# Diffusion trunk layer on one core: filler matmuls at the start, a new order of the opening steps, one weight's low part on GpSimd, pooling edges ahead, one tile's transposes in second banks

**Profiler page.** How to read it: one execution, slowest core, us unless ns; L and a number is a source line. 1 busy time by engine, 2 the same in 40 slices (tenths; PEclk the granted TensorE clock), 3 DMA queues, 4 the chain that set the end, 5 groups by cost and what they waited for, 6 DMA issues and landing times.

```text
span 771.7 us, 12568 instructions
## 1 busy us (share of the span) xinstructions
PE 749.2 (97%) x4760; PEld 676.8 (88%) x4760; DVE 486.8 (63%) x784; ACT 282.2 (37%) x496; POOL 76.5 (10%) x119
## 2 busy tenths in 40 slices
PE   4999999999899999999999999999999999999997
PEld 2689999889788878999999999999999988778785
DVE  3743566877866798565455555555555667866754
ACT  5633422122133377433232232332322424336443
POOL 4240024122113501000000000000000000000000
PEclk9999999999999999999999999999999999999999
DMA  8963119684597431232212222122122246653662
GB/s 302 360 184 113 55 38 266 134 198 133 170 302 273 145 97 32 62 103 83 82 55 81 82 77 82 59 82 82 54 82 82 64 165 209 205 174 113 217 215 85
DMA packets 98813, 104.07 MB, mean 135 GB/s; under 512 B 6919, under 2 KB 79783, under 8 KB 98647
## 3 DMA queue, kind: packets, MB, share of 16 engines
q1 hardware_dynamic: 93287, 91.64, 37.9%
q0 software_dynamic: 3632, 10.20, 5.0%
q10 hardware_dynamic: 1856, 1.71, 0.8%
HBM read 100.75 MB, written 2.80 MB: 134 GB/s over the span
## 4 chain that ended last, share of the span: by engine, by line
PE 86%; DVE 7%; ACT 3%; issue 2%; DMA 1%; SPq 0%; DVEq 0%; POOL 0%; ACTq 0%; POOLq 0%
PE PAIR L1886 48%; PE PAIR L2101 24%; PE PAIR L1905 4%; PE PAIR L1875 3%; PE PAIR L1816 1%; DMA POSC<-in_pos_col_dram 1%; DVE WLO L1261 1%; PE PAIR L1829 1%; DVE T L1680 1%; ACT WHI L997 1%; PE PAIR L1957 1%; ACT JUNK L1139 1%; PE PAIR L2057 1%; DVE XE L1491 0%; PE PAIR L1846 0%
## 5 line engine op out<-in xcount | busy, mean ns | idle before, releaser
L1886 PE MATMUL PAIR<-Hhi,WHI 128*128 128x320 f32 x904 | 212.8, 311 | 1.0 <-DVE HT L1716 0.7
L1886 PE MATMUL PAIR<-Hlo,WHI 128*128 128x320 f32 x904 | 210.6, 309 | 0.0
L1886 PE MATMUL PAIR<-Hhi,WLO 128*128 128x320 f32 x904 | 210.5, 309 | 0.0
L1886 PEld LDWEIGHTS PAIR<-Hhi,WHI 128*128 128x128 f32 x904 | 152.3, 188 | 3.9 <-DVE MODROW L1304 1.7
L1886 PEld LDWEIGHTS PAIR<-Hlo,WHI 128*128 128x128 f32 x904 | 152.7, 188 | 0.0
L1886 PEld LDWEIGHTS PAIR<-Hhi,WLO 128*128 128x128 f32 x904 | 152.2, 188 | 0.0
L1261 DVE TENSOR_TENSOR WLO<-RAW,WHI 128x1024 fp32r<-128x1024 f32 (+1 forms) x69 | 83.9, 1224 | 32.1 <-ACT WHI L997 30.2
L1194 ACT ACTIVATE UP<-PAIR 128x128 f32<-128x128 f32 x132 | 36.5, 350 | 146.9 <-PE PAIR L1886 146.9
L1745 DVE TENSOR_SCALAR CV<-UP,FW 128x642 f32<-128x642 f32 x44 | 24.4, 555 | 99.1 <-ACT UP L1194 99.1
L1749 DVE SCALAR_TENSOR_TENSOR CV<-UP,FW,CV 128x642 f32<-128x642 f32 x88 | 78.1, 888 | 11.1 <-DVE CV L1745 1.4
L997 ACT ACTIVATE WHI<-RAW 128x1024 fp32r<-128x1024 f32 (+1 forms) x69 | 71.8, 1049 | 13.5 <-DMA RAW<-in_w_in_dram 10.9
(11 more groups left out here) (276 smaller groups left out, 899.5 us busy)
## 6 DMA issues: line engine op xcount, KB each, us to landing
RAW<-in_ffn_up_dram SPq DMA_DIRECT2D x44, 512.0 KB, 3.6
RAW<-in_ffn_down_dram SPq DMA_DIRECT2D x44, 512.0 KB, 3.3
RAW<-in_w_in_dram SPq DMA_DIRECT2D x20, 512.0 KB, 7.0
RAW<-in_ada_w_dram SPq DMA_DIRECT2D x20, 512.0 KB, 4.4
WLOA<-in_ada_w_dram SPq DMA_DIRECT2D x16, 512.0 KB, 5.6
HALL<-in_ada_w_dram SPq DMA_DIRECT2D x10, 512.0 KB, 10.6
RAW<-in_w_out_dram SPq DMA_DIRECT2D x10, 512.0 KB, 7.3
X<-in_x_sample_dram POOLq DMA_DIRECT2D x4, 512.0 KB, 6.9
```

The costliest lines, as they stand in the source:

```text
L1886: last = pe.matmul(t[:, 512 * half:512 * half + HALF], w[:, n_or_slot, cols(k)], h[:, k, HALF * half:HALF * half + HALF], start=(k == 0 an ...
```

**Timings so far.**

| | before |
|---|---|
| median of 3 runs | 775.59 us |
| profiled execution, its own time | 773.74 us |
| its span | 771.7 us, mean granted TensorE clock 0.997 |
| TensorE busy | 749.2 us (97%) |
| VectorE busy | 486.8 us (63%) |
| ScalarE busy | 282.2 us (37%) |
| GpSimd busy | 76.5 us (10%) |
| TensorE idle ahead of the position matmuls (L1932), for a DMA | 5.6 us |
| idle ahead of the first transposes (L1957), for VectorE's XN | 5.1 us in 3 waits |
| idle ahead of the pooling matmuls (L2078), for VectorE's SA | 2.3 us in 2 waits |
| idle ahead of L1886, for HT; and L1829, for a DMA | 0.7 and 0.7 us |

**Reference program.**

```python
mod = silu(cond) @ ada_w + ada_b                   # 1024 -> 6 x 1024
sh1, sc1, gt1, sh2, sc2, gt2 = mod                 # x_sample has had a grid position added
h = rms_norm(x, g0) * (1 + sc1) + sh1
z = h @ w_in                                       # q,k,v,o,gates,gu,gv,pz,cb,cc,cx
y_a = sigmoid(o) * bi_mlstm(q, k, v, gates)        # chunkwise, both directions
y_b = gu * (W_s @ gv)
y_c = (window_mean_{2,4,8,16}(pz) - pz) @ pool_w * scale
y_d = cb * conv3(cc * cx)
x = x + gt1 * rms_norm(concat(y_a..y_d) @ w_out, g1)
h = rms_norm(x, g2) * (1 + sc2) + sh2
a = conv3(h @ ffn_up)                              # 1024 -> 2 x 2816
x = x + gt2 * rms_norm((silu(gate) * val) @ ffn_down, g3)
```

**Patch.** Three groups of identity matmuls, which nothing reads (`lead`), stand ahead of the position matmuls and of the first two groups of transposes. In the opening list `ar` 8 moves behind `fa` 0 (and 9 to 11 by one place likewise), `fb` 3 moves ahead of `fc` 0, and `ar` 14 and 15 stand in a row. The low part of unit 16, the first weight tile's, is made by GpSimd. `pool_edges` runs ahead of `prep` instead of inside `cx`, and at `cx` the low part of the next weight is made behind the step. The transposes of token tile 3 go to the second banks of pairs 0 and 1 instead of pair 2.

```diff
-HEAD_STEPS = [("pos", 0), ("xp", 1), ("xs", 0), ("xp", 2), ("xs", 1), ("xt", 0), ("xp", 3), ...
+HEAD_STEPS = [("lead", 6), ("pos", 0), ("lead", 8), ("xp", 1), ("xs", 0), ("xp", 2), ("xs", 1), ("xt", 0), ("lead", 14),
...
-              ("rows", 1), ("mod", 0), ("warm", 8), ("ar", 8), ("fa", 0), ("ar", 9), ("fa", 1), ("ar", 10), ("fb", 0),
-              ("ar", 11), ("fb", 1), ("ad", 2), ("split", 3), ("fa", 2), ("fb", 2), ("ar", 12), ("fa", 3), ("ar", 13),
-              ("rows", 2), ("fc", 0), ("ar", 14), ("fc", 1), ("ar", 15), ("ad", 3), ("fb", 3), ("rows", 3), ("mod", 1),
-              ("fc", 2), ("fc", 3)]
+              ("ar", 6), ("ar", 7), ("ad", 1), ("warm", 3), ("rows", 1), ("mod", 0), ("warm", 8), ("fa", 0), ("ar", 8),
+              ("fa", 1), ("ar", 9), ("fb", 0), ("ar", 10), ("fb", 1), ("ar", 11), ("ad", 2), ("split", 3), ("fa", 2),
+              ("fb", 2), ("fa", 3), ("fb", 3), ("ar", 12), ("fc", 0), ("ar", 13), ("rows", 2), ("fc", 1), ("ar", 14),
+              ("ar", 15), ("ad", 3), ("fc", 2), ("rows", 3), ("mod", 1), ("fc", 3)]
...
+EDGES_AT = {ROUNDS.index(("cx", j)): j for j in range(2)}
...
-OUT_PAIR = {... ("out", "tr", 3): 2, ...
+OUT_PAIR = {... ("out", "tr", 3): 0, ...
...
+        def turned(g, t, k):
+
+            return PAIR[k // 4][:, 512 + P * (k % 4):640 + P * (k % 4)] if g == 3 else t[:, cols(k)]
... GpSimd
+            pool.wait_ge(release[0][0], release[0][1])
+            pool.wait_ge(hi_split, splits_to[HEAD_UNITS + 1])
+            pool.tensor_tensor(lo_place(HEAD_UNITS)[:, 0:D], raw_at(HEAD_UNITS), hi_place(HEAD_UNITS)[:, 0:D].bitcast(F32),
+                               ALU.subtract).then_inc(lo_split, 1)
             pool.wait_ge(area_in[HEAD_UNITS - 1], 16)
... VectorE
-                    if not is_split(u):
+                    if not is_split(u) or u == HEAD_UNITS:
                         continue
+                    if u == HEAD_UNITS + 1:
+                        dve.wait_ge(lo_split, 1)
...
                     g, d = MUNITS[n]
 
+                    if n and n - 1 in EDGES_AT:
+                        pool_edges(EDGES_AT[n - 1])
...
                 elif kind == "cx":
 
-                    pool_edges(n)
...
-                if s[0] == "ht":
+                if s[0] in ("ht", "cx"):
                     mix(s)
                     split_to(goal[at_])
                     continue
... TensorE
+                elif kind == "lead":
+                    pe.wait_ge(pool_made, 8)
+                    for i in range(n):
+                        pe.matmul(PAIR[3][:, 4 * P:5 * P], IDENT[:, :], IDENT[:, :], start=True, stop=True)
...
-                        last = pe.transpose(t[:, cols(k)], XN2[:, g % 2, cols(k)], IDENT[:, :])
+                        last = pe.transpose(turned(g, t, k), XN2[:, g % 2, cols(k)], IDENT[:, :])
...
-                    pe.wait_ge(drained[s[1]], USE[("up", s[1])][2])
+                    pe.wait_ge(drained[s[1]], USE[("up", s[1])][2] if s[1] else USE[("out", "tr", 2)][3])
...
             pe.wait_ge(n_lo, TILES)
+            pe.wait_ge(drained[0], USE[("up", 0)][2])
```

More of the change, by code:

```diff
@@ L57 @@
 AW = TOK + 2
-HEAD_STEPS = [("pos", 0), ("xp", 1), ("xs", 0), ("xp", 2), ("xs", 1), ("xt", 0), ("xp", 3), ("xs", 2), ("xt", 1), ("ar", 0),
[6 rows of a table removed]
+HEAD_STEPS = [("lead", 6), ("pos", 0), ("lead", 8), ("xp", 1), ("xs", 0), ("xp", 2), ("xs", 1), ("xt", 0), ("lead", 14),
[6 rows of a table added]
 HEAD_STEPS += [(kind, k) for k in range(4, 8) for kind in ("fa", "fb", "fc")]
@@ L147 @@
                            ("tr", 4), ("uh", 2), ("hi", 4), ("lo", 3), ("uh", 3), ("lo", 4)])
-OUT_PAIR = {("out", "tr", 0): 0, ("out", "tr", 1): 1, ("out", "tr", 2): 0, ("out", "tr", 3): 2, ("out", "tr", 4): 3,
+OUT_PAIR = {("out", "tr", 0): 0, ("out", "tr", 1): 1, ("out", "tr", 2): 0, ("out", "tr", 3): 0, ("out", "tr", 4): 3,
             ("out", "ht", 1): 3, ("out", "p2", 5): 3, ("down", "p2", 10): 3, ("down", "p2", 11): 3}
@@ L220, in plan_pairs @@
     for at_, s in enumerate(PLAN):
-        if s[0] in ("prep", "B", "C", "xs", "pos", "mod", "split", "xp", "ar", "warm", "fa", "fb", "fc"):
+        if s[0] in ("prep", "B", "C", "xs", "pos", "mod", "split", "xp", "ar", "warm", "lead", "fa", "fb", "fc"):
             continue
@@ L1166, in _ @@
                     for k in range(KC // 2):
-                        last = scaled_copy(HT2[:, g % 2, k, :], t[:, cols(k)], 1, int(g > 0), k)
+                        last = scaled_copy(HT2[:, g % 2, k, :], turned(g, t, k), 1, int(g > 0), k)
                     last.then_inc(drained[USE[("out",) + s][0]], 1)
@@ L1715, in _ @@
                     for k in range(KC // 2, KC):
-                        last = dve.tensor_scalar(HT2[:, g % 2, k, :], t[:, cols(k)], AMOD[:, 1, int(g > 0), k:k + 1],
+                        last = dve.tensor_scalar(HT2[:, g % 2, k, :], turned(g, t, k), AMOD[:, 1, int(g > 0), k:k + 1],
                                                  MODC[:, 24 + k, int(g > 0):int(g > 0) + 1], ALU.mult, ALU.add)
```

**After the run.** The edit cost 1.5% of the run time.

The changed kernel took 787.89 us (median of 4 runs, 785.44 to 789.98), the kernel before 776.43 us in the same set (4 runs, 775.03 to 777.91). The ratio is 1.0146, 95% interval 1.0109 to 1.0183: slower by some 11.4 us.

The account below looks back on a forecast made before the run. TensorE, busy 97% of the span, was taken as the bound, so only its idle and slow stretches could be won: 3.3 + 0.3 + 1.8 + 0.7 = 6.1 us off 775.59, so 769.5 us, range 767.0 to 772.8.

Parts of the forecast that it names:

- late weights: Strongest way to the other side: low part and prep so late that the next weight tile waits over 2 us; about 777 us.
- The second pooling: TensorE's 1.97 us wait for VectorE's multiply into SA plus 1.6 us of slow clock goes; 3.6 us, taken as 3.3.
- The first pooling: The same reordering at the first pooling was to give 0.3 us more.
- GpSimd's part: In the opening, GpSimd's work was to free VectorE early; no size of its own, within the opening's 1.8 us.
- GpSimd is slow: Opening, part of the way to about 777 us: GpSimd's slow subtraction delays fa 0; its half-width add takes 1.27 us.
- The opening: Faster transposes, ar 8 behind fa 0, VectorE freed, and 14 and 15 in a row; sum 1.8 us.
- warm transposes: In the opening, fillers were to bring eight early transposes from 1.94 us to the later 1.10 us.
- an earlier start: In the opening, ar 8 behind fa 0 was to take away 0.72 us of waiting for its load.
- the two units in a row: In the opening, 14 and 15 in a row were to let the second half start 1.5 us earlier.
- the expected 1 us of chain: In the opening, the last tile's normalising hangs on the early transposes, by about 1 us.
- Tile 3's 0.7 us: At the up-projection's start, tile 3's transposes in second banks were to remove 0.74 us of waiting.

**Why the prediction was wrong.**

The prediction was 769.5 us against 775.59 us before, 6 us faster. Measured were 787.89 us against 776.43 us, 1.46% or about 11.4 us slower.

**The main cause: putting the pooling edges ahead of `prep` made ScalarE issue the stores of the final state late, and with the stores there the weight loads jammed.** The edges take 2.8 us on VectorE in the kernel before and 3.4 us in their new place. `prep` now stands behind them, ScalarE's exponential behind `prep`, and the eight stores behind the exponential, at 153.00 us. From the first store to the next batch of loads there were 17.2 us before (144.82 to 162.00) and 13.4 us after (153.00 to 166.40). From 160 to 166 us the engines moved 28 GB/s, one load took 11.12 us to issue, TensorE stood 2.64 and 5.03 us, and the granted clock was 0.50 around and behind that. With the stores alone issued three mixer units later, and all else as changed, the ratio to the kernel before fell from 1.0146 to 1.0024 (9.4 us) and the issue took 1.08 us. With the edges and the low part at `cx` put back it fell to 1.0039. That late weight slots alone are not the cause is shown by the kernel before with only the low part behind `cx`: its first loads stood as close to the next batch (10.6 us in both), its stores were on time, and it was 1.9 us faster.

**The step that failed:** the prediction put the cost of moving the edges at nothing outside VectorE's order. It followed VectorE and TensorE and the next weight tile through this place, and named late weights as the danger, at about 777 us in all, but never asked what stands in ScalarE's queue behind `prep`. What stands there, the stores, cost 9.4 us.

The loads just behind these stores were slow before the change too, most likely for the same reason. Three loads of 512 KB took 13.7, 15.8 and 22.7 us to land before, 19.3, 23.9 and 29.4 us after, and 6.5, 7.6 and 10.7 us with the stores moved away. Before the change TensorE had no wait for them.

**The second pooling was to give 3.3 us.** The prediction added the wait for VectorE's product and the slow clock behind it. The wait did fall, from 1.97 to 0.17 us. But the change also pushed VectorE's copy into MODROW back, TensorE waited 1.48 us for it right behind the pooling, and the granted clock was 0.59 from 216 to 220 us, much as it had been 0.50 and 0.70 over 4 us before. The wait was moved and not removed. (The first pooling's wait of 0.36 us did go, as forecast.) The term itself was too large: VectorE was busy through this stretch (3.90 us from 194 to 198 us before, 3.61 us from 212 to 216 us after), so reordering its work changed which wait showed. In the kernel before with only the low part behind cx both waits were short (0.26 and 1.06 us), the clock stayed at 1.00 and 1.9 us were gained: part of what was forecast here was real, and it came from the low part's place. The edges' move added to that only once the stores were out of the way, if at all (1.0024 against 1.0039, which also differ in the low part's place, and whose intervals overlap). The edges ahead of `prep` without the low part's move were not run.

**GpSimd's part was to free VectorE.** It held VectorE up. The rows of the kernel after:

```profile
27.90 2.36 POOL L874 TENSOR_TENSOR WLO<-RAW,WHI 128x1024 fp32r<-128x1024 f32 x1 [2.44 <-ACT WHI L1006]
...
27.98 2.81 DVE L1638 TENSOR_SCALAR HNEW<-Y,AMOD,MODC 128x128 f32<-128x128 f32 x2
...
31.71 0.56 PE L1887 MATMUL PAIR<-Hlo,WHI 128*128 128x320 f32 x2 [1.92 <-DVE Hlo L1663]
```

Two small operations that take 0.80 us took 2.81 us while GpSimd subtracted. In the kernel with the stores later another operation was hit, by the same amount:

```profile
27.75 2.35 POOL L874 TENSOR_TENSOR WLO<-RAW,WHI 128x1024 fp32r<-128x1024 f32 x1 [2.47 <-ACT WHI L1006]
...
27.98 2.14 DVE L1301 TENSOR_TENSOR MODC<-MODC,BCOL 128x8 f32<-128x8 f32 x1
```

An addition of 8 values per partition, 0.17 us in the changed kernel, took 2.14 us. In the changed kernel TensorE then stood 1.92 us for Hlo, and the price by ratios is 1.7 to 2.1 us (two pairs of kernels; the first pair's difference is within the noise, the second's barely outside it). The clock was 0.83 on average from 30 to 40 us. How much of that is GpSimd's isn't shown: it was 1.00 with this part alone put back, but 0.83 again with the edges put back as well. The Trainium skill, SBUF — State Buffer, in the section Who interferes with whom, says that VectorE instructions with two SBUF inputs or in a 2-port mode share an exclusive port pair with GpSimd, and that the loser is blocked for the whole instruction; the trace agrees, in that the operation that starts just after GpSimd's ends about when it does (30.12 and 30.10 us). The prediction's danger was that GpSimd is slow. It was about as slow as estimated (2.36 us for twice the half of 1.27 us), but what cost was that VectorE couldn't work beside it.

**The opening was to give 1.8 us** by warm transposes, an earlier start and the two units in a row. The transposes did get short (1.94 to 1.04 us), and `fa` 0 started 1.1 us earlier when VectorE made the low part. But the last transposes, which wait for VectorE's XN, began at 24.09 against 24.15 us, so the expected 1 us of chain was not there. And two units in a row didn't bring the second half forward: with `fb` 3 and others now ahead of them they came later (46.02 against 43.90 us for the last unit's start before), only one tile chunk stood behind `rows` 3 to cover the modulation instead of two, and TensorE waited 1.16 us there instead of 0.28. In that kernel, with the edges and VectorE's low part as before, the second half began at 50.42 instead of 47.87 us, though `fa` 0 had begun 1.1 us earlier. Of these 3.7 us, by estimate 1.7 us are waits (0.37, 0.58 and 1.16 us instead of 0.16 and 0.28), 1.7 us the clock (0.83 instead of 1.00 over 10 us), and some 0.6 us `ar` 8, which now lies in between; together that is a little too much. Fillers, order and tile 3's transposes together measured 1.0012 (0.9997 to 1.0027): no gain. How much of this each of the fillers and the order bears was not separated.

**Tile 3's 0.7 us** were right in the trace: the wait of 0.74 us is gone in every kernel with the change, and the distance to the kernel before falls from 17.5 us at the output stage's first transpose to 16.5 us at the end.

What stays open: whether of the stores the columns of NS or the rows of CSO do the harm, since both groups were moved together, and why the loads' packets are so slow behind them. In the slow stretch it isn't the stores' own packets that fill the engines: 984 of their queue's 1,136 packets were through by 157 us, none moved from 157 to 166 us, and the last 152 moved after 166 us. The stores later in the kernel before, without the rest of the change, were not run.

**What to carry to other kernels.**

When work is moved ahead on one engine, list what every other engine issues behind it, transfers above all. A store that nobody waits for can cost more than the wait that was removed, if it slides towards the next batch of loads. Work given to GpSimd isn't beside VectorE's by itself: look whether VectorE's instructions get longer in the same microseconds. And an idle TensorE can be charged twice, once idle and once at the lower clock (here 7.7 and 5.5 us), so look which wait takes the place of the one that is removed.

**What the runs showed of the hardware.**

- Three loads of 512 KB, issued from 2.8 us behind the first of eight stores (0.13 MB in packets under 512 bytes), took 13.7 to 22.7 us to land in the kernel before and 19.3 to 29.4 us in the changed one, against 6.5 to 10.7 us with the stores moved away. From 160 to 166 us the changed kernel moved 28 GB/s, and 279 GB/s with the stores moved away.
- The stores' own packets: 1 GB/s at an engine share of 0.20 from 154.5 to 155.1 us, while the columns of NS moved (one value per partition), and 157 GB/s at a share of 0.66 from 153.9 to 154.1 us, while rows of CSO moved (64 values each). The Trainium skill, DMA: Bandwidth & Descriptors, in its specifications, has transfers under 512 bytes below line rate because of read-modify-write; the trace agrees that the columns are slow, and shows no reason for it. What the stores did to the loads of other queues is this case's measurement.
- While GpSimd's subtraction of 2.35 us ran, a VectorE operation of 0.17 us took 2.14 us; beside one of 2.36 us, a pair of operations of 0.80 us took 2.81 us.
